# Attention output rows in another order, their operands made straight from x, and half of the squares summed on TensorE

## The diff under test

The 16 tiles are made in the order 0, 1, 8, 9, 2, 3, 10, 11 and so on, with the weight units loaded in that order. The high halves' operands are made from x and a negated gain (`vneg`) instead of a scaled copy of both halves. VectorE writes the low parts of a tile after the addition of the next (`x_low`). The squares of tiles 0 to 7 still go through GpSimd; those of 8 to 15 go to TensorE, which multiplies them by ones two tiles later, the last two after the second product of the first column. x is written to memory in four parts instead of two, and one weight split of the second column comes ahead of two additions of weights.

```diff
 R_A11, R_A21, R_A22, R_A12 = range(4)
+O_UNITS = [0, 4, 1, 5, 2, 6, 3, 7]
+O_TILE = [2 * u + n for u in O_UNITS for n in range(2)]
...
         t1s = split_x.take("t1s", [P, KH, TH])
-        nb = split_x.take("nb", [P, 4, TH])
+        nb = split_x.take("nb", [P, 2, 2, TH])
+        vneg = split_x.take("vneg", [P, KD])
...
@@ -504,6 +507,10 @@
 
             return h * 4 + MIXERS.index(mixer)
 
+        def square_slot(g):
+
+            return sq_tmp[:, 1, :] if g % 2 == 0 else rstd[:, :]
+
...
+            with sp.Fori(3, U_O // RING) as i:
                 for j in range(RING):
...
+            for n in range(U_O // RING * RING, U_FFN):
                 sp.wait_ge(lo_ready, n - RING + 1)
-                sp.dma_start(w_raw[:, n % RING, :], wall[n]).then_inc(landed[n % RING], 16)
+                sp.dma_start(w_raw[:, n % RING, :], wall[n if n < U_O else U_O + O_UNITS[n - U_O]]).then_inc(landed[n % RING], 16)
...
-            sp.wait_ge(x_kept[1], 16)
+            sp.wait_ge(x_kept[1], 32)
...
             pool.wait_ge(ssq, S_FFN)
-            for k in range(KD):
-                c = S_FFN * KD + k
-                pool.wait_ge(sq_done, c + 1)
+            def keep_x(n):
+                pool.dma_start(x_mid[:, n:n + 4, :], x_t[:, n:n + 4, :]).then_inc(x_kept[n // KH], 16)
+
+            at = S_FFN * KD
+            for k in range(KH):
+                pool.wait_ge(sq_done, at + O_TILE.index(k) + 1)
                 if k == 0:
-                    nc.gpsimd.tensor_copy(sq_sum[:, :], sq_tmp[:, c % 2, :]).then_inc(sq_added, 1)
+                    nc.gpsimd.tensor_copy(sq_sum[:, :], sq_tmp[:, 0, :]).then_inc(sq_added, 2)
                 else:
-                    pool.wait_ge(sq_added, c)
-                    nc.gpsimd.tensor_tensor(sq_sum[:, :], sq_sum[:, :], sq_tmp[:, c % 2, :], ALU.add).then_inc(sq_added, 1)
-                if k == KH:
-                    pool.dma_start(x_mid[:, 0:KH, :], x_t[:, 0:KH, :]).then_inc(x_kept[0], 16)
-            pool.dma_start(x_mid[:, KH:KD, :], x_t[:, KH:KD, :]).then_inc(x_kept[1], 16)
+                    pool.wait_ge(sq_added, at + 2 * k)
+                    nc.gpsimd.tensor_tensor(sq_sum[:, :], sq_sum[:, :], sq_tmp[:, 0, :], ALU.add).then_inc(sq_added, 2)
+                if k == 6:
+                    keep_x(0)
+                    keep_x(KH)
+            pool.wait_ge(sq_done, at + KD)
+            keep_x(KH + 4)
+            keep_x(4)
...
-            for m in range(KD):
-                if m % 2 == 0:
-                    splits(Index(U_O + m // 2), 1)
+            for e in range(KD):
+                if e % 2 == 0:
+                    splits(Index(U_O + e // 2), 1)
+                m = O_TILE[e]
                 k = m % KH
+                act.wait_ge(evacuated, O_O + e + 1)
                 if m < KH:
-                    square_x(O_O, S_FFN, Index(m))
                     copy_hi(parts[:, 4, 0, k, :], x_t[:, m, 0:TH], gain(m)).then_inc(early_hi, 1)
                     act.wait_ge(t_sum, k + 1)
                     copy_hi(t1s[:, k, :], t1s[:, k, :], gain(m)).then_inc(early_hi, 1)
                     act.wait_ge(early_hi, 3 * k + 2)
                     copy_hi(parts[:, 5, 0, k, :], t1s[:, k, :], -1.0).then_inc(early_hi, 1)
+                    act.wait_ge(sq_added, S_FFN * KD + 2 * k)
+                    nc.scalar.activation(sq_tmp[:, 0, :], x_t[:, m, :], ACT.Square).then_inc(sq_done, 1)
                 else:
-                    act.wait_ge(evacuated, O_O + m + 1)
-                    act.wait_ge(mid_lo, k)
-                    act.wait_ge(mid_in, 2 * k)
-                    copy_hi(nb[:, 2:4, :].rearrange("p a t -> p (a t)"), x_t[:, m, :], gain(m)).then_inc(b2_in, 1)
-                    square_x(O_O, S_FFN, Index(m))
+                    copy_hi(parts[:, 2, 0, k, :], x_t[:, m, 0:TH], gain(m)).then_inc(mid_hi, 1)
                     act.wait_ge(mid_in, 2 * k + 1)
-                    copy_hi(parts[:, 0:3, 0, k, :], nb[:, 0:3, :]).then_inc(mid_hi, 1)
-                if m == 12:
+                    copy_hi(parts[:, 0:2, 0, k, :], nb[:, k % 2, :, :]).then_inc(mid_hi, 1)
+                    if k >= 2:
+                        act.wait_ge(sq_ones, k - 1)
+                    nc.scalar.activation(square_slot(k), x_t[:, m, :], ACT.Square).then_inc(sq_done, 1)
+                if e == 12:
                     part_split(0)
-                if m == 15:
+                if e == 15:
                     part_split(1)
...
-            act.wait_ge(x_kept[0], 16)
+            act.wait_ge(x_kept[0], 32)
...
+            def ones_square(g):
+
+                pe.wait_ge(sq_done, S_FFN * KD + O_TILE.index(KH + g) + 1)
+                for k in range(2):
+                    mm = nc.tensor.matmul(ps_b[:, k, 0:TH], ones(), half(square_slot(g), k), start=g == 0, stop=False)
+                mm.then_inc(sq_ones, 1)
+
...
                        o_hi, o_lo, (2, TH))
+                if O_TILE[m - 2] >= KH:
+                    ones_square(O_TILE[m - 2] - KH)
...
                 elif i in (P_NT2, P_B21, P_T3):
-                    pe.wait_ge(mid_hi, k + 1)
-                    pe.wait_ge(mid_lo, k + 1)
+                    pe.wait_ge(mid_hi, 2 * k + 2)
+                    pe.wait_ge(mid_lo, 2 * k + 2)
...
                 if q == 0:
-                    sum_squares(S_FFN)
+                    ones_square(KH - 2)
+                    ones_square(KH - 1)
+                    pe.wait_ge(sq_added, (S_FFN + 1) * KD)
+                    for k in range(2):
+                        mm = nc.tensor.matmul(ps_b[:, k, 0:TH], ones(), half(sq_sum, k), start=False, stop=True)
+                    mm.then_inc(ssq, 1)
                 pe.wait_ge(snap, 4 * q + 1)
...
@@ -2324,16 +2353,16 @@
                                         ALU.add).then_inc(sum4, 1)
 
             dve.wait_ge(stored, 32)
-            for m in range(KD):
-                if m % 2 == 0:
-                    splits(Index(U_O + m // 2), 1)
-
-                dve.wait_ge(half_used, 2 * U_O + m + 1)
-                add_to_x(Index(O_O + m), m)
-                dve.wait_ge(evacuated, O_O + m + 1)
+            link(ts(vneg[:, :], vec[:, V_FFN:V_FFN + KD], -1.0, None, ALU.mult))
+
+            def minus(m):
+                return vneg[:, m:m + 1]
+
+            def x_low(e):
+
+                m = O_TILE[e]
                 k = m % KH
                 if m < KH:
-                    tt(t1s[:, k, :], x_t[:, m, 0:TH], x_t[:, m, TH:T], ALU.add).then_inc(t_sum, 1)
                     dve.wait_ge(early_hi, 3 * k + 1)
                     stt(parts[:, 4, 1, k, :], x_t[:, m, 0:TH], gain(m), parts[:, 4, 0, k, :], ALU.mult,
                         ALU.subtract).then_inc(early_lo, 1)
@@ -2341,21 +2370,41 @@
                     stt(parts[:, 5, 1, k, :], t1s[:, k, :], -1.0, parts[:, 5, 0, k, :], ALU.mult,
                         ALU.subtract).then_inc(early_lo, 1)
                 else:
-                    dve.wait_ge(b2_in, k + 1)
-                    link(tt(nb[:, 0, :], nb[:, 3, :], t1s[:, k, :], ALU.subtract))
-                    stt(nb[:, 1, :], x_t[:, k, TH:T], gain(k), nb[:, 3, :], ALU.mult, ALU.subtract).then_inc(mid_in, 1)
-                    stt(t1s[:, k, :], nb[:, 0, :], -1.0, nb[:, 2, :], ALU.mult, ALU.subtract).then_inc(mid_in, 1)
-                    dve.wait_ge(mid_hi, k + 1)
-                    tt(parts[:, 0:3, 1, k, :], nb[:, 0:3, :], parts[:, 0:3, 0, k, :], ALU.subtract).then_inc(mid_lo, 1)
-                if m == 12:
+                    dve.wait_ge(mid_hi, 2 * k + 1)
+                    stt(parts[:, 2, 1, k, :], x_t[:, m, 0:TH], gain(m), parts[:, 2, 0, k, :], ALU.mult,
+                        ALU.subtract).then_inc(mid_lo, 1)
+                    dve.wait_ge(mid_hi, 2 * k + 2)
+                    tt(parts[:, 0:2, 1, k, :], nb[:, k % 2, :, :], parts[:, 0:2, 0, k, :], ALU.subtract).then_inc(mid_lo, 1)
+
+            for e in range(KD):
+                m = O_TILE[e]
+                k = m % KH
+                dve.wait_ge(half_used, 2 * U_O + e + 1)
+                add_to_x(Index(O_O + e), m)
+                if e % 2 == 0:
+                    splits(Index(U_O + e // 2), 1)
+                dve.wait_ge(evacuated, O_O + e + 1)
+                if m < KH:
+                    tt(t1s[:, k, :], x_t[:, m, 0:TH], x_t[:, m, TH:T], ALU.add).then_inc(t_sum, 1)
+                else:
+                    dve.wait_ge(early_hi, 3 * k + 3)
+                    link(stt(nb[:, k % 2, 0, :], x_t[:, m, TH:T], gain(m), t1s[:, k, :], ALU.mult, ALU.subtract))
+                    stt(nb[:, k % 2, 1, :], x_t[:, k, 0:TH], minus(k), nb[:, k % 2, 0, :], ALU.mult,
+                        ALU.subtract).then_inc(mid_in, 1)
+                    stt(t1s[:, k, :], x_t[:, m, 0:TH], minus(m), nb[:, k % 2, 0, :], ALU.mult,
+                        ALU.subtract).then_inc(mid_in, 1)
+                if e:
+                    x_low(e - 1)
+                if e == 12:
+                    add_1(0)
                     part_split(0)
```

(18 more changed lines are left out.)

## What the kernel has to compute

```python
x = x + cross_attend(rms_norm(x, norm_cross), mk, mv, w_q, w_o)
ffn, ffn_st = conv_ffn(rms_norm(x, norm_ffn), w_up, w_fconv, w_down, ffn_prefix)
x = x + ffn

def cross_attend(hn, k, v, w_q, w_o):
    ...
    return o.reshape(nb, t, MEM_WIDTH) @ w_o

def rms_norm(x, g):
    xf = x.astype(jnp.float32)
    y = xf * lax.rsqrt(jnp.mean(xf * xf, axis=-1, keepdims=True) + EPS)
    return (y * g.astype(jnp.float32)).astype(x.dtype)

def conv_ffn(hn, w_up, w_fconv, w_down, prefix):
    up = hn @ w_up
    ...
```

## Baseline

| what | measured |
|---|---|
| time, median of 3 runs | 2425.19 us (2425.16 to 2428.82) |
| the profiled execution: its own time, its span | 2427.44 us, 2425.9 us |
| busy over the span: TensorE, VectorE, ScalarE, GpSimd | 97%, 61%, 39%, 14% |
| 1000 to 1020 us: TensorE busy, matmuls | 20.00 us, 159 |
| 900 to 980 us, four stretches of 20 us: VectorE busy | 15.73, 15.81, 15.62, 16.89 us |
| the same: TensorE busy | 15.05, 13.69, 13.78, 9.80 us |
| the same: granted TensorE clock | 1.00, 0.91, 0.74, 0.74 |
| projection, first eight tiles: starts of a pair | 894.35, 902.59, 910.84 us |
| last eight: starts of a tile | 936.46, 942.10 us |
| first and last addition to x | 885.7 and 962.8 us |
| VectorE, mean: `t1s` sum L2336, remainder L2341, three-operand L2347, L2414 | 0.44, 0.43, 0.58, 0.50 us |
| VectorE, mean: three-operand L2338, L2346 | 1.20, 1.54 us |
| weight split or addition of weights on VectorE | 1.22 us |

### One profiled run, no edit

The page is one execution under the profiler, slowest core; times in us unless marked ns, Lnnn a source line. Parts: engine busy times, 40 slices in busy tenths (PEclk is TensorE's granted clock), DMA queues, the critical chain, the costliest instruction groups (busy, mean ns, idle before and its releaser), DMA issues. The chain is left out here.

```text
span 2425.9 us, 44616 instructions
## 1 busy us (share of the span) xinstructions
PE 2362.9 (97%) x18773; PEld 2339.9 (96%) x18773; DVE 1481.9 (61%) x1855; ACT 936.2 (39%) x1491; POOL 335.6 (14%) x335
## 2 busy tenths in 40 slices
PE   9999999999999995999999999999999999999997
PEld 8999999999999985899999999999999999999997
DVE  6823645546522567888888888888888522332226
ACT  6422222223322344555555555555555411221114
POOL 0010101010111012222212222222212000000004
PEclk9999999999999998999999999999999999999998
DMA  7332434232622222433333333333333632422222
GB/s 287 105 119 88 113 88 118 82 111 84 228 88 91 96 93 95 146 111 119 119 119 119 111 112 108 108 117 119 119 119 137 244 96 88 166 88 91 90 90 92
DMA packets 88673, 285.59 MB, mean 118 GB/s; under 512 B 15672, under 2 KB 20104, under 8 KB 86432
## 3 DMA queue, kind: packets, MB, share of 16 engines
q1 hardware_dynamic: 82224, 248.12, 31.8%
q0 software_dynamic: 6112, 34.62, 4.0%
q10 hardware_dynamic: 144, 0.05, 0.0%
HBM read 257.23 MB, written 25.52 MB: 117 GB/s over the span
## 5 line engine op out<-in xcount | busy, mean ns | idle before, releaser
L1721 PE MATMUL ps_out<-parts,w_hi 128*128 128x272 f32 x2448 | 464.5, 290 | 12.7 <-ACT w_hi L1148 9.7
L1774 PE MATMUL ps_out<-d_part,w_hi 128*128 128x272 f32 x2560 | 426.3, 289 | 6.7 <-DVE x_t L2489 3.2
L1377 PE MATMUL ps_out<-a_hi,w_hi 128*128 128x272 f32 x1952 | 406.8, 290 | 0.9 <-DVE w_lo L1830 0.9
L1377 PE MATMUL ps_out<-a_lo,w_hi 128*128 128x272 f32 x1952 | 404.0, 288 | 0.0
L1377 PE MATMUL ps_out<-a_hi,w_lo 128*128 128x272 f32 x1952 | 403.9, 289 | 0.0
L1721 PEld LDWEIGHTS ps_out<-parts,w_hi 128*128 128x128 f32 x2448 | 384.7, 189 | 13.8 <-ACT w_hi L1148 9.9
L1774 PEld LDWEIGHTS ps_out<-d_part,w_hi 128*128 128x128 f32 x2560 | 361.3, 189 | 7.4 <-issue 3.9
L1721 PE MATMUL ps_out<-parts,w_lo 128*128 128x272 f32 x1224 | 354.2, 289 | 0.0
L1721 PE MATMUL ps_a<-parts,w_hi 128*128 128x272 f32 x1680 | 319.7, 290 | 3.0 <-DVE w_lo L2287 3.0
L1377 PEld LDWEIGHTS ps_out<-a_hi,w_hi 128*128 128x128 f32 x1952 | 305.6, 188 | 5.0 <-issue 4.1
L1377 PEld LDWEIGHTS ps_out<-a_lo,w_hi 128*128 128x128 f32 x1952 | 305.7, 188 | 0.0
(11 more groups left out here) (428 smaller groups left out, 3472.5 us busy)
## 6 DMA issues: line engine op xcount, KB each, us to landing
w_raw<-in_wall SPq DMA_DIRECT2D x322, 512.0 KB, 4.2
raw_far<-in_wall SPq DMA_DIRECT2D x84, 512.0 KB, 4.5
hidden<-cv SPq DMA_DIRECT2D x43, 256.0 KB, 4.3
d_in<-hidden SPq DMA_DIRECT2D x10, 1088.0 KB, 11.2
x_t<-in_x SPq DMA_DIRECT2D x4, 1088.0 KB, 9.2
x_t<-in_x POOLq DMA_DIRECT2D x4, 1088.0 KB, 10.4
x_mid<-x_t POOLq DMA_DIRECT2D x2, 2176.0 KB, 6.9
x_t<-x_mid POOLq DMA_DIRECT2D x4, 1088.0 KB, 9.9
```

The source lines that it names most:

```text
L1377: ins_ = nc.tensor.matmul(out_bank(o, k)[:, 0:n[1]][:, ::-1], w, a[:, c, m:m + n[1]][:, ::-1], start=first and t == 0, stop=last and t == 2)
L1721: mm = nc.tensor.matmul(out[:, ::-1], w, t[:, a, k, :][:, ::-1], start=fresh and k == 0 and j == 0, stop=k == KH - 1 and j == 2, skip_grou ...
L1774: mm = nc.tensor.matmul(down_view(j)[:, k, :][:, ::-1], w, half(h[:, a, :], k)[:, ::-1], start=d == units[0] and b == 0 and t == 0, stop=d ...
```

## Measured

The edit saved 1.0% of the run time.

The kernel after takes 2404.15 us (median of 4 runs, 2403.74 to 2405.83) against 2427.01 us for the kernel before in the same comparison: a ratio of 0.9899, 95% interval 0.9887 to 0.9911, or 24.5 us of 2425 (22.9 us by the medians). The forecast was 14 us.

| stretch | before, us | after, us | difference, us |
|---|---|---|---|
| first addition to x starts at | 885.66 | 886.77 | +1.1 |
| first addition to last addition | 77.18 | 56.73 | -20.4 |
| last addition to second product of the first column | 6.97 | 5.34 | -1.6 |
| second to third product (the sum of squares lies here) | 6.22 | 8.78 | +2.6 |
| third to sixth product | 11.56 | 11.55 | 0.0 |

The account below looks back on a forecast made before the run. The prediction took VectorE to bound the output projection, barely ahead of TensorE. Gains of 11 us in the stretch, 3 and 2 us in waits, less 2.2 us for squares, net 14 us: 2411 us, range 2404 to 2419.

Parts of the forecast that it names:

- VectorE sets the pace of the projection: Output projection: VectorE is the slowest engine; TensorE needs 3.0 us a tile but waits 17.5 us for additions to x.
- TensorE's forecast part of four tiles: Output projection after the change: TensorE needs 12.1 us plus 2.2 for two squares, against VectorE's 15.9 us.
- Fifteen tiles take 66 us: First to last addition to x: 60 us of tiles, 5 of split and weight additions, 1 of waits; 66 against 77.1.
- Why VectorE need not wait for ScalarE: Output projection: low parts written one tile later leave VectorE hardly waiting for ScalarE; small waits put at 1 us.
- Light and heavy tiles mixed: Output projection: mixing the tiles was named beside halved GpSimd additions and later low parts, with no size of its own.
- The wait for the next weights, 9.7 us, shrinks by 3: Behind the last addition: less VectorE work in the last tile and no GpSimd beside it cut this wait by 3 us.
- Two squares behind the second product cost 2.2 us: After the second product: two squares on TensorE, 1.1 us each, count 2.2 us against the gain.
- The weight split ahead of two additions takes 2 of 3.0 us: Start of the second column: splitting its weights ahead of two weight additions removes 2 us of a 3.0 us wait.
- The way to slower: Saving half the first eight tiles of x 10 us late delays second-column weights, squares stall TensorE: 2431 us; slower, chance 0.04.

## Afterwards

### Why the direction was right and the size too small

The main cause of the gain of 24.5 us (22.9 by the medians) is that VectorE, which sets the pace of the output projection in the kernel before, adds the sixteenth tile to x 56.7 us after the first and not 77.2 us. Within this stretch its waits fell from 16.2 to 4.5 us, and what GpSimd's additions add to the duration of its operations fell from 13.9 to 4.7 us.

Two parts of the change were put alone into the kernel before. With the operands of tiles 8 to 15 (heavy here, tiles 0 to 7 light) made straight from x, without the copy that ScalarE had to scale first and the long copy of three parts behind it, and with ScalarE's squares behind the operands, the gain is 12.4 us (ratio 0.9949); the waits fell to 9.9 us and the lengthening to 7.3 us. With half of the squares taken from GpSimd and given to TensorE the gain is 10.2 us (0.9958); the lengthening fell to 5.7 us, and the waits stayed at 16.6 us. Taken back one at a time from the kernel after, all squares through GpSimd cost 3.1 us (2.5 us of stretch), the low parts at once 2.7 us (3.1 us of stretch), and the old order 0.3 us, which is no difference.

The 12.4 and 10.2 us add up to 22.6 us, but that does not make the gain their sum: the kernel takes 2417.2 us with the operands from x alone and 2407.3 us with everything but the move of the squares, so 8 to 10 us come with the other parts of the change, together. Of these the late low parts and the order cost 2.7 and 0.3 us when taken back. The weight splits, which now stand behind the addition to x and not ahead of it, and the stores of x in four parts were not tried alone, so how the rest is shared stays open.

**VectorE sets the pace of the projection.** Right for the kernel before: TensorE waited 17.5 us for the additions to x, and 1.2 us after. TensorE's granted clock is a rival here: it was 0.91 over the stretch before (0.50, that is 1.2 of 2.4 GHz, from 950 to 955 us) and 1.00 after. It did not set the stretch, since VectorE waited for TensorE only ahead of the first addition (1.6 us). TensorE's forecast part of four tiles, 12.1 us and two squares, fits into the 15.2 us in which the pattern of four tiles repeats after. There the two engines are nearly level: of 56.7 us TensorE is busy for 53.0 us and VectorE for 51.5 us.

**Fifteen tiles take 66 us.** This is the step that failed: 56.7 us were measured, so the gain there was 20.4 us and not 11, and this term carries the whole miss. It was wrong in four places, worked out from the timeline. Eight overlaps with GpSimd were taken at 1.2 us, about 9 us in all; they lengthened VectorE's operations by 4.7. The 1.2 us is right for an operation that begins with GpSimd's addition (the sum that takes 0.44 us took 1.64, twice), but most of the others met a weight split that had not yet begun when GpSimd did, or the addition to x. The durations of the records were added up as if they followed each other, while 59 of the 82 operations start some 0.08 us before the one ahead of them ends: 4.1 us, less small gaps. Weight splits were counted for all tiles, though they run two units ahead and the last two pairs have none, and the low parts of the fifteenth tile were counted too, which fall behind the stretch: with smaller differences in the count 3.9 us. Against these, waits were put at 1 us and came to 4.5. From 65.6 us: 65.6 - 4.3 - 4.1 - 3.9 + 3.5 = 56.8.

**Why VectorE need not wait for ScalarE.** The result was right (16.2 us of waits for ScalarE became 4.1), the reason given was mostly not the one. The forecast put it on low parts written one tile later. With the low parts written at once all waits rose only from 4.5 to 5.8 us and the time by 2.7 us. More of it is the operands. In the kernel before a heavy tile waited 0.89 us for the scaled copy of both halves and 0.60 us for the long copy of three parts:

```profile
937.29 0.44 DVE L2345 TENSOR_TENSOR nb<-nb,t1s 128x272 f32<-128x272 f32 x1 [0.89 <-ACT nb L1130]
...
940.41 1.01 DVE L2349 TENSOR_TENSOR parts<-nb,parts 128x816 fp32r<-128x816 f32 x1 [0.60 <-ACT parts L1130]
```

With the operands from x alone both waits are gone, and 9.9 us of others remain, 5.8 of them for weight splits. All waits together fell to 4.5 us only with the rest of the change. Moving ScalarE's square behind the operands of the light tiles alone changed nothing (ratio 1.0001).

**Light and heavy tiles mixed.** The forecast named this beside the other parts. With the old order 0 to 15 and all else of the change the kernel took 2404.49 us, against 2404.15. VectorE's work is the same in any order, and TensorE is fast enough in either.

**The wait for the next weights, 9.7 us, shrinks by 3.** It shrank by 4.0, to 5.7 us. Only 1.6 us of it is gained: the second product starts 5.3 us behind the last addition to x instead of 7.0. The rest is that the first product starts nearer to that addition, 3.5 us ahead of it (940.00 and 943.50 us) instead of 6.0 (956.83 and 962.84 us).

**Two squares behind the second product cost 2.2 us.** They cost 1.8 us, from 954.22 to 956.05 us:

```profile
954.22 1.08 PE L1680 MATMUL ps_b<-sq_tmp,cst 128*128 128x272 f32 x4
955.14 1.08 PE L1680 MATMUL ps_b<-rstd,cst 128*128 128x272 f32 x4
956.05 1.08 PE L1763 MATMUL ps_b<-sq_sum,cst 128*128 128x272 f32 x4
```

The way from the second to the third product grew by 2.6 us, from 6.22 to 8.78. The other 0.7 us is the second product itself, 5.38 us and not 4.66: its mean granted clock was 0.52 after and 0.62 before.

**The weight split ahead of two additions takes 2 of 3.0 us.** The whole wait is gone, but that is not shown to be this split's doing. With only the squares moved, and the old order of split and additions, the wait is gone as well; with only the operands from x, and the old order, 2.5 us of it remain. In the kernel after without squares on TensorE the first product of the second column does not wait, but the second waits 1.9 us. It seems that the two squares hold up TensorE ahead of it, which gives the second column's weights the time to be ready, so the 1.8 us of the squares and the 3.1 us given back are probably in part one and the same time. The split's order was not tried by itself, and its share stays open.

**The way to slower.** The forecast named a late save of half of the first eight tiles to memory, with squares in TensorE's queue stalling its tiles. The late save did not hold up anything: TensorE has no wait there that it did not have before. The squares in TensorE's queue did stall it, for 2.1 us in all, but VectorE waited for TensorE only 0.3 us within the stretch.

### What to carry to other kernels

Where one engine sets the pace, count its time from the starts of its operations and not from their durations, and list its waits with what ended each: here one of the two large gains, 12.4 us, was an operand that no longer went through another engine first. What a remedy is worth depends on what else is in: moving half of GpSimd's squares gave 10.2 us in the kernel before, and taking the move back from the kernel after cost 3.1 us. A reordering that only shares out the same work of the slowest engine needs a test of its own before it is kept for its own sake.

### What the runs showed of the hardware

How much a GpSimd addition costs VectorE depends on what VectorE does then. An operation with two operands in SBUF that GpSimd holds up ends about 0.3 us behind GpSimd's: 1.69 for 0.50 us, 1.64 for 0.44 us, beside an addition of 1.35 us. The addition to x, which reads one operand from PSUM, took 0.71 us beside a GpSimd addition and 0.72 without. The same sixteen squares lengthened VectorE's work by 13.9 us in the kernel before and by 7.3 us with the operands from x, where GpSimd's additions fall partly beside the addition to x and partly into waits ahead of weight splits. The Trainium skill, page "SBUF — State Buffer", section "Who interferes with whom", says that a VectorE instruction with two SBUF inputs contends with a GpSimd instruction that reads SBUF, and one with at most one SBUF input does not; the traces agree, with these numbers. The same section says that the order of issue decides which of the two is blocked. In the kernel before, one heavy tile shows the other outcome, GpSimd's addition taking 1.66 us and VectorE's operation its 0.50 us:

```profile
926.05 0.50 DVE L2346 SCALAR_TENSOR_TENSOR nb<-x_t,vec,nb 128x272 f32<-128x272 f32 x1
926.11 1.66 POOL L846 TENSOR_TENSOR sq_sum<-sq_sum,sq_tmp 128x544 f32<-128x544 f32 x1 [3.81 <-ACT sq_tmp L1065]
```

There VectorE's record starts 0.06 us ahead. In another tile it starts 0.04 us ahead, at 937.77 against 937.81 us, and yet VectorE's operation is the one held up, so at that distance the recorded starts do not tell which comes first.

VectorE's records overlap: operations of 0.50 us start 0.415 us apart (910.59, 911.01, 911.42 us). The page "Perfetto Trace Analysis" of the Trainium skill, section "Optimizing Scalar/DVE Operations", gives about 60 ns of data-access overhead for VectorE on SBUF and says that profiled latency is about twice this, since the half with the write's acknowledgement overlaps with the next instruction. The trace agrees in kind, with 0.08 us of overlap.
